# Expert feed-forward: one block's transposes are issued after the next two products instead of before them

## What was changed

In quad 1 the transposes of block 3 (`4 * q - 1`) are issued after the two plain products of operation 3 instead of before them. ScalarE and VectorE take the two halves of that block, `hidden_hi` and `hidden_lo`, one weight copy (subtract) later in their own order. The operations are the same in kind and number.

```diff
@@ TensorE, seven_products
                 product(OTHER[q], mixed(0), *ready(2), True, True)
-                if q:
-                    hidden_transposes(e, 4 * q - 1)
                 ready(3)
                 if q:
                     written(-2)
...
                 plain(PLAIN[q][0], 0, 0, SLOT_OF[SEVEN][PER * q + 3], False)
                 plain(PLAIN[q][1], 0, 1, SLOT_OF[SEVEN][PER * q + 3], True)
+                if q:
+                    hidden_transposes(e, 4 * q - 1)
                 copied(1)
@@ ScalarE, stage_e7
                     hi(1)
                     hi(2)
+                    hi(3)
                     if q:
                         hidden_hi(e, 4 * q - 1, False)
-                    hi(3)
                     part(1, 5, CHAIN[q])
@@ VectorE, stage_e7
                     lo(1)
                     lo(2)
+                    lo(3)
                     if q:
                         hidden_lo(e, 4 * q - 1)
-                    lo(3)
                     sum_4(e, q)
```

## What the kernel has to compute

```python
h = jax.nn.silu(jnp.einsum('ecd,edf->ecf', xe, w_gate)) * jnp.einsum('ecd,edf->ecf', xe, w_up)
ye = jnp.einsum('ecf,efd->ecd', h, w_down) * gate[..., None].astype(x.dtype)
out = jnp.zeros_like(tok).at[idx.reshape(-1)].add(ye.reshape(-1, D))
```

## Where the time went without the edit

| what | before |
|---|---|
| median of three runs | 3081.77 us (3077.34 to 3082.23) |
| the profiled execution, its span | 3081.2 us, 3079.4 us |
| TensorE matmul busy | 2981.1 us, 97% |
| VectorE busy | 2361.3 us, 77% |
| ScalarE busy | 1685.7 us, 55% |
| GpSimd busy | 725.0 us, 24% |
| mean granted TensorE clock | 0.989 of full speed |
| chain that ended last | TensorE 76%, VectorE 10%, issue 7% |

### Its profile

The page is one execution under the profiler, slowest core; times in us unless marked ns, Lnnn a source line. Parts: engine busy times, 40 slices in busy tenths (PEclk is TensorE's granted clock), DMA queues, the critical chain, the costliest instruction groups (busy, mean ns, idle before and its releaser), DMA issues.

```text
span 3079.4 us, 43187 instructions
## 1 busy us (share of the span) xinstructions
PE 2981.1 (97%) x15416; PEld 2520.3 (82%) x15416; DVE 2361.3 (77%) x2327; ACT 1685.7 (55%) x2045; POOL 725.0 (24%) x373
## 2 busy tenths in 40 slices
PE   8999999999959999999999999999999999999998
PEld 7998989978848888888888888888888888888886
DVE  6546999986674587786978779697887978778678
ACT  3226888861123465565656556565565656556466
POOL 2445242401130032130312203032130303204000
PEclk9999999999979999999999999999999999999999
DMA  6332001123354475766557566565755657566586
GB/s 219 109 120 65 13 30 32 35 77 130 119 189 160 141 223 194 238 191 213 183 190 250 176 215 203 204 215 176 263 175 203 195 191 234 189 231 191 205 289 244
DMA packets 371435, 532.68 MB, mean 173 GB/s; under 512 B 36624, under 2 KB 311824, under 8 KB 371344
## 3 DMA queue, kind: packets, MB, share of 16 engines
q1 hardware_dynamic: 356464, 488.47, 46.8%
q0 software_dynamic: 10656, 38.80, 4.8%
q10 hardware_dynamic: 4224, 4.19, 0.4%
HBM read 470.59 MB, written 60.82 MB: 173 GB/s over the span
## 4 chain that ended last, share of the span: by engine, by line
PE 76%; DVE 10%; issue 7%; POOLq 2%; ACT 2%; POOL 1%; DVEq 1%; DMA 0%; SPq 0%; ACTq 0%
PE ps_y L1182 23%; PE ps_gu L1142 16%; PE ps_y L1142 7%; PE ps_gu L1132 7%; PE ps_o L1008 6%; PE ps_y L1132 4%; PE ps_pv L947 3%; PE ps_t L935 3%; DVE w_l L2003 2%; DVE w_raw L2010 2%; PE ps_x L1168 2%; PE ps_s L853 1%; PE ps_s L852 1%; DVE nmax L1817 1%; ACT w_h L1555 1%
## 5 line engine op out<-in xcount | busy, mean ns | idle before, releaser
L2003 DVE TENSOR_TENSOR w_l<-w_raw,w_h 128x2048 fp32r<-128x2048 f32 x464 | 1051.6, 2286 | 209.4 <-ACT w_h L1555 208.9
L1555 ACT ACTIVATE w_h<-w_raw 128x2048 fp32r<-128x2048 f32 x468 | 890.2, 1915 | 325.2 <-DVE w_raw L2010 141.0
L2394 POOL TENSOR_TENSOR idx_s<-idx_e,no_shift 128x2 uint32<-128x2 uint32 x15 | 71.6, 4774 | 1431.6 <-ACT xg L1590 1431.6
L1182 PE MATMUL ps_y<-w_h,hh 128*128 128x512 f32 x1024 | 324.3, 398 | 0.0
L1182 PE MATMUL ps_y<-w_l,hh 128*128 128x512 f32 x1024 | 316.7, 390 | 0.0
L1182 PE MATMUL ps_y<-w_h,hl 128*128 128x512 f32 x1024 | 316.0, 390 | 0.0
L1142 PE MATMUL ps_gu<-w_h,x_h 128*128 128x512 f32 x704 | 279.5, 397 | 0.0
L1142 PE MATMUL ps_gu<-w_h,x_l 128*128 128x512 f32 x704 | 274.6, 390 | 0.0
L1142 PE MATMUL ps_gu<-w_l,x_h 128*128 128x512 f32 x704 | 274.3, 390 | 0.0
L2010 DVE TENSOR_TENSOR w_raw<-w_raw 128x2048 f32<-128x2048 f32 x112 | 255.7, 2283 | 0.0
L2397 POOL DMA_INDIRECT acc_d<-xg,idx_s x30 | 247.1, 8235 | 17.2 <-issue 17.2
(11 more groups left out here) (359 smaller groups left out, 6493.1 us busy)
## 6 DMA issues: line engine op xcount, KB each, us to landing
w_raw<-in_w_gate SPq DMA_DIRECT2D x256, 512.0 KB, 4.4
w_raw<-in_w_up SPq DMA_DIRECT2D x256, 512.0 KB, 6.2
w_raw<-in_w_down SPq DMA_DIRECT2D x128, 1024.0 KB, 6.3
xin<-in_x SPq DMA_DIRECT2D x16, 512.0 KB, 5.9
xln_d<-xln SPq DMA_DIRECT2D x16, 512.0 KB, 5.6
res<-xln_d SPq DMA_DIRECT2D x16, 512.0 KB, 3.3
h_d<-hid SPq DMA_DIRECT2D x16, 512.0 KB, 2.6
acc_d<-acc SPq DMA_DIRECT2D x16, 512.0 KB, 2.6
```

Source lines behind the costliest of these rows:

```text
L1182: last = nc.tensor.matmul(ps_y[g][:, c2 * 512:(c2 + 1) * 512], a[:, k, tok], w[:, slot, kk * D + c2 * 512:kk * D + (c2 + 1) * 512], start= ...
L1555: nc.scalar.activation(w_h[:, SLOT_OF[kind][n], :], w_raw[:, HOME_OF[kind][c], :], ACT.Copy).then_inc(w_hi, 1)
L2003: nc.vector.tensor_tensor(w_l[:, slot, :], w_raw[:, home, :], w_h[:, slot, :].bitcast(f32), ALU.subtract).then_inc(w_lo, 1)
```

## Timing with the edit

The edit saved 0.77% of the run time.

The changed kernel took 3056.09 us (median of 4 runs, 3054.91 to 3056.97); the kernel before 3079.59 us (4 runs, 3077.34 to 3082.23). The ratio is 0.9923, 95% interval 0.9906 to 0.994: 23.5 us faster.

What follows compares the result with a forecast made beforehand. The prediction took the kernel to be bound by TensorE where the change acts. A removed stall of 25.5 us less 1.4 us coming back gave 24 us, so 3058 us, range 3052 to 3067.

Steps and rivals of the forecast that it cites:

- The stall and its releaser: Before block 3's transposes TensorE waits once per middle expert, 14 times, for VectorE's `hl` subtract of block 2.
- The products moved ahead were ready: The 24 matmuls put before block 3's transposes, some 5.4 us, need only the first subtract's weight half, done near 1520.2.
- The size of the stall: Before block 3's transposes: 2.05 - 0.23 = 1.82 us per expert, all on the path, 14 x 1.82 = 25.5 us.
- What comes back: At block 4's transposes the `work` products end just in time, 1538.15 against 1538.16; 0.1 us per expert allowed, 1.4 us.
- The rest of the expert moves up: Later work on VectorE and ScalarE mostly waits for TensorE and moves up with it; no separate size given.
- The way to the other side: Block 3's later `hl` slips both `work` products 0.68 us, block 4's transposes wait: 9.5 us more, 3091 us; slower 0.02.

## Afterwards

### Why the prediction was right

It forecast 24 us less, as 25.5 us for a removed stall less 1.4 us given back later; 23.5 us were measured. The main cause is that TensorE's queue no longer stands still at block 3's transposes. Before, it stood there in each of the 14 middle experts until VectorE's `hl` of block 2 (the low half of the block transposed before, the last reader of the PSUM bank) freed the one bank that all these transposes use. Removing that took 26.4 us from the places around these transposes, and 2.7 us came back at the next block's. The list of waits puts the stall at 23.5 us (14 waits of about 1.7 us); that this equals the measured gain is chance, because the list counts a stall only from the modelled end of the matmul before it.

- **The stall and its releaser: right.** Before, the transposes started 2.05 us after the last matmul of the product ahead of them; after, they follow the two plain products at 0.23 us. That the wait on `hl` is the cost was shown by taking it away in another manner: with TensorE's order as before, and `hl` of block 2 computed one weight subtract earlier on VectorE, the kernel took 3060.01 us against 3079.68 us, with no stall left at that place.
- **The products moved ahead were ready: right.** The forecast was that they need only a weight half that is made before `hl`. In the trace of before that half was done at about 1520.2 us (the first of two subtracts of 2.2 us from 1517.98), and yet its product started at 1523.53, behind the stalled transposes. The Trainium skill, on its page "TensorE: Matmul & The Clock Gate", section "Part 3: Packing small matmuls — row/col tiling", has it that matmuls start and end strictly in program order. The trace agrees: products that were ready stood 1.87 us per expert behind four transposes.
- **The size of the stall: a little small.** The forecast took 1.82 us per expert, the 2.05 us from matmul to transposes less the pitch of 0.23 us. From matmul to matmul around the transposes 2.46 us became 0.59 us, which is 1.87 us; over all 14 experts 26.4 us, where 25.5 us were forecast.
- **What comes back: right in its place and kind, too small.** The forecast was that block 4's transposes, now wanted earlier, would just meet the two VectorE products (`work`) that they transpose: it had these products end 0.01 us before the transposes are wanted, and allowed 0.1 us. In the trace of after they ended at 1532.22 us, when the transposes were wanted (1531.99 us and the pitch of 0.23 us), and the transposes started 0.13 us later. Matmul to matmul 0.59 us became 0.77 us in this expert, and 2.7 us were lost in all, where 1.4 us were allowed. The forecast led up to this with block 3's `hl` going behind a weight subtract on VectorE. That order does not matter: with TensorE's order changed alone, and the copies in their old order, the kernel took 3056.28 us, and the same delay stood there (0.37 us before the transposes, 0.36 in the changed kernel). What matters is that over this stretch TensorE got 1.86 us shorter and VectorE, which works without a gap, only 0.47 us.
- **The rest of the expert moves up: right.** 1.87 - 0.18 = 1.69 us per expert gives 23.7 us, and 23.5 us were measured, so next to nothing else was lost.
- **The way to the other side** was that the later `hl` of block 3 makes VectorE's queue longer, without an earlier start, until block 4's transposes wait for the whole gain. The longer queue is real: with the copies' new order alone, and TensorE as before, the `work` products came 0.61 us later behind the same subtracts, but the kernel took 3080.19 us against 3079.68 us, because the transposes came later still. In the changed kernel the same products came 0.47 us earlier instead, mainly because the weight subtract no longer waited 0.38 us for ScalarE's weight copy, which had waited for the plain products that TensorE now does sooner.

The closeness is partly luck: the stall was 0.9 us larger than forecast and the give-back 1.3 us larger, and the two nearly cancel.

The slack won is wide: with `hl` of block 2 delayed on VectorE by another addition and weight sum, the changed kernel took 3056.98 us against 3056.09 us, and the transposes still came 0.9 us behind that `hl`.

The Trainium skill, on its page "Perfetto Trace Analysis", section "Optimization Strategy", says that one gap repeated on the engine that should be saturated can mean that there are too few buffers. The trace agrees in so far as each gap (about 1.7 us, 14 times) ended when the single bank `ps_x` came free. Here the order of the work hid the wait and no second bank was given; that was not tried.

### What to carry to other kernels

Where an in-order engine waits again and again at one instruction, look at what stands behind it: if that work has its inputs already, put as much of it ahead as the wait is long. Here 5.4 us of products ahead covered a stall of 1.8 us with room to spare (smaller amounts were not tried), while moving up the releaser instead gave 19.7 of 23.5 us, because its own input was not ready: VectorE waited 0.27 us for it. Then look for the next place where the same engine meets the queue that it overtook: that queue sets what is given back, and it is read from the length of its gapless stretch, not from the one instruction that was moved.

### What was unexpected

The list of waits loses the small delay before block 4's transposes: for the kernel after, TensorE's matmul waits from 1000 to 2780 us are empty. It shows only among the waits of the weight loads (total us, times, longest us), in 13 experts under "issue" (with one other gap of 0.2 us) and in the fourteenth with the releaser's name:

```profile
PEld ps_x L1168 <- issue: 5.4, 14, 0.4
...
PEld ps_x L1168 <- DVE work L2080: 0.4, 1, 0.4
```

The matmuls' own slip is smaller than these 0.4 us: 0.18 us in the expert shown. The recorded matmuls are 0.39 us long and 0.23 us apart, so a delay shorter than their overlap leaves no idle time between them. It is read from the starts, not from the list of waits.
